# Row sums of a modulation product: a ones vector as the stationary operand in place of the moving one

**Profile.** The page is one execution under the profiler, slowest core; times in us unless marked ns, Lnnn a source line. Parts: engine busy times, 40 slices in busy tenths (PEclk is TensorE's granted clock), DMA queues, the critical chain, the costliest instruction groups (busy, mean ns, idle before and its releaser), DMA issues.

```text
span 2502.7 us, 33443 instructions
## 1 busy us (share of the span) xinstructions
PE 2482.8 (99%) x12605; PEld 2094.3 (84%) x12605; DVE 1889.6 (76%) x3358; ACT 1236.4 (49%) x1828; POOL 22.9 (1%) x39
## 2 busy tenths in 40 slices
PE   8999999999999999999999999999999999999999
PEld 7888888888888888878888869888888898888887
DVE  7888988898888888675555556666986767668865
ACT  4444444444444444445555456453455665544553
POOL 0000000000000000000000000000000000000000
PEclk9999999999999999999999999999999999999999
DMA  8787778777877786655545536444455544444554
GB/s 308 268 296 277 260 261 296 276 268 254 301 263 269 265 294 248 218 178 168 160 156 181 169 101 203 152 135 146 157 162 184 178 153 154 145 137 152 168 168 136
DMA packets 266545, 517.03 MB, mean 207 GB/s; under 512 B 16672, under 2 KB 21760, under 8 KB 265744
## 3 DMA queue, kind: packets, MB, share of 16 engines
q1 hardware_dynamic: 264144, 507.91, 59.6%
q0 software_dynamic: 1696, 6.47, 1.0%
q10 hardware_dynamic: 544, 0.52, 0.1%
HBM read 512.76 MB, written 2.10 MB: 206 GB/s over the span
## 4 chain that ended last, share of the span: by engine, by line
PE 88%; DVE 8%; issue 2%; ACT 2%; DMA 0%; DVEq 0%; SPq 0%; ACTq 0%
PE proj L590 14%; PE proj L592 14%; PE proj L591 14%; PE proj L1288 8%; PE proj L1290 8%; PE proj L1289 8%; PE scores L762 3%; DVE w_lo L1935 2%; DVE arena L2080 1%; PE proj L1280 1%; PE proj L1283 1%; PE proj L1282 1%; PE proj L630 1%; PE turn L769 1%; PE proj L621 1%
## 5 line engine op out<-in xcount | busy, mean ns | idle before, releaser
L1935 DVE TENSOR_TENSOR w_lo<-w_raw,w_hi 128x1024 fp32r<-128x1024 f32 (+1 forms) x739 | 896.4, 1221 | 278.8 <-ACT w_hi L1330 220.1
L1330 ACT ACTIVATE w_hi<-w_raw 128x1024 fp32r<-128x1024 f32 (+1 forms) x739 | 773.2, 1053 | 605.8 <-PE proj L592 368.8
L590 PE MATMUL proj<-w_hi,xt_lo 128*128 128x512 f32 x1628 | 648.8, 399 | 3.8 <-DVE w_lo L1935 3.7
L592 PE MATMUL proj<-w_hi,xt_hi 128*128 128x512 f32 x1628 | 635.3, 390 | 0.0
L591 PE MATMUL proj<-w_lo,xt_hi 128*128 128x512 f32 x1628 | 634.1, 389 | 0.0
L1288 PE MATMUL proj<-w_hi,xt_lo 128*128 128x512 f32 x976 | 395.6, 405 | 0.0
L1290 PE MATMUL proj<-w_hi,xt_hi 128*128 128x512 f32 x976 | 381.2, 391 | 0.0
L1289 PE MATMUL proj<-w_lo,xt_hi 128*128 128x512 f32 x976 | 380.5, 390 | 0.0
L590 PEld LDWEIGHTS proj<-w_hi,xt_lo 128*128 128x128 f32 x1628 | 306.0, 188 | 65.9 <-issue 4.2
L592 PEld LDWEIGHTS proj<-w_hi,xt_hi 128*128 128x128 f32 x1628 | 305.5, 188 | 65.5
L591 PEld LDWEIGHTS proj<-w_lo,xt_hi 128*128 128x128 f32 x1628 | 306.2, 188 | 59.9
(11 more groups left out here) (431 smaller groups left out, 2746.4 us busy)
## 6 DMA issues: line engine op xcount, KB each, us to landing
w_raw<-in_dsa_w_in_dram SPq DMA_DIRECT2D x159, 1024.0 KB, 7.4
w_raw<-in_w_in_dram SPq DMA_DIRECT2D x120, 1024.0 KB, 5.1
arena<-in_w_ada_dram SPq DMA_DIRECT2D x192, 512.0 KB, 6.0
w_raw<-in_w_out_dram SPq DMA_DIRECT2D x32, 1024.0 KB, 5.2
w_raw<-in_mla_w_in_dram SPq DMA_DIRECT2D x24, 1024.0 KB, 5.1
w_raw<-in_dsa_w_out_dram SPq DMA_DIRECT2D x16, 1024.0 KB, 5.0
w_raw<-in_mla_w_out_dram SPq DMA_DIRECT2D x16, 1024.0 KB, 5.0
w_raw<-in_mla_w_ukv_dram SPq DMA_DIRECT2D x8, 1024.0 KB, 5.5
```

The source lines that it names most:

```text
L590: mm(o, xt[1][:, k0 + kk, tok], WH[:, c % 2, k, 0:n], start=first, stop=False)
L592: ins = mm(o, xt[0][:, k0 + kk, tok], WH[:, c % 2, k, 0:n], start=False, stop=last)
L1330: A(hi[:, 2 * q:2 * q + 2, 0:n], RAW[:, c % 4, 2 * q:2 * q + 2, 0:n], ACT.Copy).then_inc(hi_made, 1)
L1935: V.tensor_tensor(lo[:, ks, 0:n], RAW[:, c % 4, ks, 0:n], hi[:, ks, 0:n].bitcast(F32), ALU.subtract).then_inc(lo_made, 1)
```

**Old kernel.**

| what | value |
|---|---|
| time, median of 3 | 2504.38 us |
| the three runs one by one | 2504.6, 2504.19, 2504.38 us |
| span of the profiled execution (no separate time of it is on record) | 2502.7 us |
| TensorE (PE) busy | 2482.8 us (99%), 12605 matmul instructions |
| VectorE (DVE) busy | 1889.6 us (76%) |
| ScalarE (ACT) busy | 1236.4 us (49%) |
| GpSimd (POOL) busy | 22.9 us (1%) |
| chain that ended last | PE 88%, DVE 8%, issue 2%, ACT 2% |
| granted TensorE clock | full (9 in all 40 slices) |
| DVE w_lo subtraction, 128x1024 | 739 times, mean 1221 ns |
| ACT w_hi rounding, 128x1024 | 739 times, mean 1053 ns |
| DVE accumulation of the modulation, 128x256 | 720 times, mean 479 ns |

**Computes.**

```python
c_act = jax.nn.silu(c)                       # (1, 2048)
for l in range(DEPTH):                       # 2 layers
    shift, scale, gate = jnp.split(c_act @ w_ada[l] + b_ada[l], 3, axis=-1)
    h = rms_norm_2(x, norm_w[l]) * (1.0 + scale[:, None, :]) + shift[:, None, :]
    ...
    x = x + gate[:, None, :] * y
```

**Modification.**

`columns` is gone. For each of the 24 groups, ScalarE rounds the accumulator to fp32r (`AHI`), VectorE subtracts to get the low part (`ALO`), and TensorE multiplies a 128x32 stationary operand of ones with both parts, 512 columns each, into the second turn bank (`join_rows`). ScalarE copies row 0 of the result to SBUF, and GpSimd starts a DMA that writes it to a row in DRAM. After the last group one DMA reads the 24 rows back as 96 rows of 128, one transpose in the MLA stage (slot 33) turns them into columns, and VectorE adds them to the bias there. The buffers lie where the constants of later stages used to be, so that those are loaded by GpSimd after the turn (`K_TRI` to `K_END`); the part of them that MLA needs was moved ahead in the table. A join is placed three slots after its last accumulation, and never at the slot of a Q or K transpose or the one ahead of it.

```diff
+BASES = [group_base(i, g) for i in range(DSA_ITERS) for g in range(GROUPS)]
 BUSY_SLOTS = {group_base(i, g) + d for i in range(DSA_ITERS) for g in range(GROUPS)
               for d in (-17, -16, -9, -8, -2, 0, 2, 4, 6, 8)}
 ADA_SLOTS = [s for s in range(8, DSA_HALVES - 4) if s not in BUSY_SLOTS]
 ADA_AT = [ADA_SLOTS[a * len(ADA_SLOTS) // ADA_PIECES] for a in range(ADA_PIECES)]
+ADA_GROUPS = DEPTH * ADA_COLS
+
+
+def ada_ends():
+
+    turns = {group_base(i, g) + d for i in range(DSA_ITERS) for g in range(GROUPS)
+             for at in (Q_TURN, K_TURN) for d in (at - 1, at)}
+    ends = []
+    for e in range(ADA_GROUPS - 1):
+        slot = ADA_AT[ADA_K * e + ADA_K - 1] + 3
+        while slot in turns:
+            slot += 1
+        ends.append(slot)
+    return ends + [group_base(DSA_ITERS - 1, 2) + 11]
+
+
+ADA_END = ada_ends()
+AT_ADA_ROWS = 33
 
 
...
 
+        with nc.sbuf_tensor("ada_rounded", [P, K_END], F32R) as ada_rounded:
+            ADR = ada_rounded
         CST = sb("constants", K_END)
+        ada_sums = nc.dram_tensor("ada_sums", [ADA_GROUPS, BW], F32, kind="Internal").ap()
+        AHI, ALO = ADR[:, K_TRI:K_TRI + BW], ADR[:, K_TRI + BW:K_TRI + 2 * BW]
+        AONES = ADR[:, K_TRI + 2 * BW:K_TRI + 2 * BW + 32]
+        AROW = CST[0:1, K_TRI + 2 * BW + 32:K_TRI + 3 * BW + 32]
+        AROWS = CST[:, K_TRI + 3 * BW + 32:K_TRI + 3 * BW + 160]
         IDENT = CST[:, K_ID:K_ID + 128]
         TRI = CST[:, K_TRI:K_TRI + 128]
...
@@ -796,39 +823,34 @@
                 mm(PV[:, 256:512], PTS[:, h, 128:256], vals(0), start=True, stop=False)
                 mm(PV[:, 256:512], PTS[:, h, 256:384], vals(1), start=False, stop=True).then_inc(S("diff_attended"), 1)
 
-            def columns(e, seen):
-
-                l, b = e // ADA_COLS, e % ADA_COLS
-                pe.wait_ge(ada_summed, e + 1)
-                pe.wait_ge(max_found, seen + 1)
-                for q in range(4):
-                    at = 384 + 48 * l + 4 * b + q
-                    ins = mm(SP[:, at:at + 1], ACC[:, e % 2, q * P:(q + 1) * P], ONES[:, 0:1], start=True, stop=True,
-                             skip_group_check=True)
-                ins.then_inc(ada_columned, 1)
+            def join_rows(e):
+
+                pe.wait_ge(ada_summed, 2 * e + 2)
+                pe.wait_ge(ada_copied, 2 * e)
+                mm(TP[1][0:32, :], AONES, AHI, start=True, stop=False)
+                mm(TP[1][0:32, :], AONES, ALO, start=False, stop=True).then_inc(ada_joined, 1)
+
+            def turn_rows():
+
+                pe.wait_ge(turn_lo, 2 + 28)
+                pe.wait_ge(ada_moved, 16 * ADA_GROUPS + 16)
+                nc.tensor.transpose(TP[1][:, 0:P], AROWS, IDENT).then_inc(ada_joined, 1)
 
             warm_up()
 
             def windows():
-
-                ends = 0
-
-                def summed(slot, seen):
-                    nonlocal ends
-                    while ends < DEPTH * ADA_COLS and ADA_AT[ADA_K * ends + ADA_K - 1] + 2 <= slot:
-                        columns(ends, seen)
-                        ends += 1
 
                 for i in range(DSA_ITERS):
                     for g in range(GROUPS):
                         a, B = 3 * i + g, group_base(i, g)
                         for src, what, at, done in ((QN, 0, Q_TURN, q_turned), (KN, 2, K_TURN, k_turned)):
                             yield B + at
+                            pe.wait_ge(ada_copied, 2 * sum(p < B + at for p in ADA_END))
                             pe.wait_ge(roped, a * 4 + what + 2)
                             if what == 0:
                                 pe.wait_ge(pt_copied, a * 4 + 1)
                                 if a == 0:
-                                    pe.wait_ge(S("ada_rows"), 1)
+                                    pe.wait_ge(tables_made, 3)
                             else:
                                 pe.wait_ge(qt_copied, a + 1)
                             for h in range(4):
...
-                            if k >= 4:
-                                summed(B + TICKS + 2 * k, 4 * a + 4)
-                summed(8 * DSA_HALVES, 48)
+
+            def ada_sums():
+
+                for e, slot in enumerate(ADA_END):
+                    yield slot
+                    q_before = sum(B + Q_TURN < slot for B in BASES)
+                    k_before = sum(B + K_TURN < slot for B in BASES)
+                    if q_before > k_before:
+                        pe.wait_ge(qt_copied, q_before)
+                    elif k_before > 0:
+                        pe.wait_ge(kt_copied, k_before)
+                    if e == ADA_GROUPS - 1:
+                        pe.wait_ge(turn_lo, 2 + 8 + 6)
+                    join_rows(e)
 
             def y_turns():
...
 
+            def ada_rounds():
+
+                for e in range(ADA_GROUPS):
+                    yield ADA_AT[ADA_K * e + ADA_K - 1] + 1
+                    act.wait_ge(ada_summed, 2 * e + 1)
+                    act.wait_ge(ada_joined, e)
+                    A(AHI, ACC[:, e % 2, :], ACT.Copy).then_inc(ada_copied, 1)
+
+            def ada_copies():
+
+                for e, slot in enumerate(ADA_END):
+                    yield slot + 1
+                    act.wait_ge(ada_joined, e + 1)
+                    act.wait_ge(ada_moved, 16 * e)
+                    A(AROW, TP[1][0:1, :], ACT.Copy).then_inc(ada_copied, 1)
+
             def y_turns():
...
                     own.sync()
-                    act.sem_inc(sin_made, 1)
+                    act.sem_inc(tables_made, 1)
                 if h == 7:
+                    own(A(AONES, ONES[:, 0:32], ACT.Copy))
+                    own.sync()
                     act.wait_ge(S("c_loaded"), 16)
-                    A(small[:, 48:64], small[:, 48:64], ACT.Silu).then_inc(c_ready, 1)
+                    A(small[:, 48:64], small[:, 48:64], ACT.Silu).then_inc(tables_made, 1)
...
             def low_half(c, q, n=BW):
 
...
@@ -2082,6 +2139,15 @@
                     dve.sem_inc(ada_used, 1)
                     if k0 == 14:
                         dve.sem_inc(ada_summed, 1)
+
+            def ada_lows():
+
+                for e in range(ADA_GROUPS):
+                    yield ADA_AT[ADA_K * e + ADA_K - 1] + 2
+                    dve.wait_ge(ada_copied, 2 * e + 1)
+                    own(V.tensor_tensor(ALO, ACC[:, e % 2, :], AHI.bitcast(F32), ALU.subtract))
+                    own.sync()
+                    dve.sem_inc(ada_summed, 1)
 
             def windows():
...
+                dve.wait_ge(tables_made, 2)
 
             def ada(slot):
 
                 for a in ada_pieces(slot):
                     e, k0 = a // ADA_K, 2 * (a % ADA_K)
-                    if k0 == 0 and e > 1:
-                        dve.wait_ge(ada_columned, e - 1)
                     dve.wait_ge(ada_loaded[a % 3], 16 * (a // 3) + 16)
                     for k in range(2):
                         for half in range(2):
...
+                    lows.upto(slot)
                     ada(slot)
-                if slot == DSA_HALVES + 16:
-                    dve.wait_ge(ada_columned, DEPTH * ADA_COLS)
-                    dve.wait_ge(S("ada_rows"), 1)
-                    own(V.tensor_tensor(ADC[:, 0:96], ADC[:, 0:96], SP[:, 384:480], ALU.add))
-                    own.sync()
-                    for l in range(LAYERS):
-                        sc = ADC[:, 48 * l + 16:48 * l + 32]
-                        own(V.scalar_tensor_tensor(out=sc, in0=sc, scalar=1.0, in1=ADC[:, 96 + 16 * l:112 + 16 * l],
-                                                   op0=ALU.add, op1=ALU.mult))
-                    own.sync()
                 if slot >= DSA_HALVES and slot % 2 and (slot - DSA_HALVES) // 2 in OUT_LAST:
...
                     yield up_start(i) + 2
+                    if i == 0:
+                        dve.wait_ge(ada_joined, ADA_GROUPS + 1)
+                        dve.wait_ge(tables_made, 3)
+                        own(V.tensor_tensor(ADC[:, 0:96], ADC[:, 0:96], TP[1][:, 0:96], ALU.add))
+                        own.sync()
+                        dve.sem_inc(ada_summed, 1)
+                        for l in range(LAYERS):
+                            sc = ADC[:, 48 * l + 16:48 * l + 32]
+                            own(V.scalar_tensor_tensor(out=sc, in0=sc, scalar=1.0, in1=ADC[:, 96 + 16 * l:112 + 16 * l],
+                                                       op0=ALU.add, op1=ALU.mult))
+                        own.sync()
                     rope_q(0)
                     yield up_start(i) + 6
...
 
-            pool.wait_ge(ada_columned, DEPTH * ADA_COLS)
-            spread(LNG, io["ln_g"][0], par_loaded)
-            spread(LNB, io["ln_b"][0], par_loaded)
+            for e in range(ADA_GROUPS):
+                if e == ADA_GROUPS - 1:
+                    pool.wait_ge(ada_summed, 2 * ADA_GROUPS)
+                    spread(LNG, io["ln_g"][0], par_loaded)
+                    spread(LNB, io["ln_b"][0], par_loaded)
```

(59 more changed lines are left out.)

**Effect.** The kernel now needs 1.6% more time.

| kernel | time, median | runs |
|---|---|---|
| before | 2504.41 us | 2504.19 to 2504.6 (4) |
| changed | 2546.2 us | 2544.34 to 2547.73 (4) |

The change makes the kernel 41.8 us slower: ratio 1.0164, 95% interval 1.0152 to 1.0176. The prediction was 2495.2 us, 0.4% faster.

A forecast was written before the change was run, and what follows sets the result against it. The prediction took TensorE to bound the stage, busy for 977.35 of 980 us. Its terms summed as 2504.4 - 10.2 (net TensorE work) + 1 (new waits) = 2495.2 us, range 2492 to 2500.

The forecast's parts named there:

- The saving on TensorE: TensorE, dilated layer: 21.4 us of old matmul groups removed, 11.0 us of joins and 0.2 us of transpose added, net -10.2 us.
- I allow 1 us of new waits on TensorE: TensorE: 1 us allowed for new waits, as the weight halves pass through VectorE and ScalarE in order.
- VectorE's 104 us of idle time over the layer: VectorE: some 104 of its 120.5 us of idle time were to remain after 16.6 us of added subtractions.
- The way to the other side: Handshakes between engines delay weight halves by 0.5 us or more per group, 12 us and more, about 2507 us; slower by over 0.2%: 0.05.
- The late constants and the final turn: Constants loaded late and rows turned into columns: tens of microseconds or more of room, counted as nothing.
- The row transfers: Transfers of the summed rows: tens of microseconds or more of room, counted as nothing.
- the sum of TensorE's prices: TensorE: -21.4 us for old groups, +11.0 for joins at 0.46 each, +0.2 for a transpose, together -10.2 us.

**Why the prediction was wrong.**

A half is one piece of the weight stream (two k-tiles of a chunk), a slot is a half's number, and every engine hangs its side work on slots; the join is the pair of matmuls with ones that sums an accumulator's rounded part and its low part.

**Main cause: the join stands on TensorE ahead of the place at which VectorE makes its operand.** The change lets TensorE ask for the low part right after weight half a + 3 (a: the slot of the last accumulation), while VectorE makes it behind weight half a + 5 and all the side work up to there. Whenever VectorE is less than two halves ahead, TensorE stands still although its next weights are ready. It did so 17 times, 36.5 us in all, up to 5.4 us at once, and each of these waits ended 0.15 to 0.17 us after VectorE had finished the low part. The two joins that the placing rule had put one slot further back did not wait. With the join two or four slots later and all work kept, the idle time before the joins is gone and the kernel takes 2502.2 us instead of 2546.2. With the join left where it was, but the low part and its subtraction left out, the join waits 1.8 us in all and the kernel takes 2492.2 us. A bare wait for VectorE at that slot, put into the kernel before with no arithmetic added, makes it 18.2 us slower (2523.3 against 2505.1 us). That the rest of the loss comes from the rounding and the subtraction, which make the signal later still, is argued and was not measured.

**Second part of the loss: the clock.** After seven of the waits, of 2.02 to 5.39 us, TensorE ran at half the clock for a while; matmuls that start 0.23 us apart elsewhere started 0.43 us apart. The mean granted clock was 0.995 of full, which is (1 - 0.995) x 2542.5 = 12.7 us of full-clock time, an upper bound for this part as some of it lies within the waits. Counted from the starts of the matmuls, six of the seven cost 1.6 to 1.8 us each; the seventh runs into matmuls of the attention scores and can't be counted so. The Trainium skill, "TensorE: Matmul & The Clock Gate", Part 1, says that idleness takes the array to 1.2 GHz and gives a spacing of 426.7 ns there for 512 columns; the 0.43 us of this trace agrees. For full clock it gives 215.7 ns, and here it is 0.23 us with a weight load ahead of each matmul; the measurement decides. Idle time (36.1 us more in the dilated layer), clock (12.7) and saved matmuls (-10.2) add up to 38.6 us, the span grew by 39.8.

**The saving on TensorE was sized about right.** The prediction took 0.89 us for an old group of four matmuls and 0.46 for a join, which with one transpose more makes -10.2 us in all. In a timeline of TensorE in the changed kernel, a join without a wait starts at 134.53 and the next projection matmul at 135.00, 0.47 us later:

```profile
134.30 0.39 PE L619 MATMUL proj<-w_hi,xt_hi 128*128 128x512 f32 x1
134.53 0.39 PE L830 MATMUL turn<-ada_rounded 128*32 128x512 f32 x1
134.76 0.40 PE L831 MATMUL turn<-ada_rounded 128*32 128x512 f32 x1
135.00 0.40 PE L617 MATMUL proj<-w_hi,xt_lo 128*128 128x512 f32 x1
```

With the join four slots later, half of its matmuls and no subtractions the kernel takes 2490.5 us against 2504.8, 14.3 less; the sum by the same prices is 10.2 + 5.5 = 15.7.

**The step that failed: "I allow 1 us of new waits on TensorE", argued from VectorE's 104 us of idle time over the layer.** Measured in its place were 36.5 us of idle time before the joins and up to 12.7 us of clock. The step failed twice.

1. It looked at the sum of idle time and not at the order. The page's share of busy time can't tell whether an operand comes in time; the slots in the code can. TensorE at a + 3 against VectorE at a + 2, which is behind half a + 5, needs a lead of two halves out of the four that the buffers can hold. The prediction never compared the two. The old groups asked, at slot a + 2 or later, only for the accumulation of slot a, behind half a + 3, and waited 1.1 us in all.
2. Even with the join late enough, VectorE's added 16.4 us are not free, although it is idle for over 100 us of the stage. With the join late, leaving out the subtractions, the sync behind each and the second matmul of the join gave back 11.7 us (2502.2 to 2490.5), of which the matmuls are 5.5 and the subtractions with their syncs 6.2. Less than half of that showed as idle time of TensorE (2.7 us); in what other form it was lost stays open. So with the waits cured the change gains 2.9 us (2502.2 against 2505.1) and not 10. ScalarE's waiting at the rounding is not the reason: with the rounding and subtraction two slots later it waits 0.3 us there instead of 68.5, and the time is 2503.3 us.

**The way to the other side was seen and mis-sized.** The prediction said that handshakes might hold up the weight halves by 0.5 us at each of 24 groups, ending at 2507 us. The wait was at the join itself and not for weight halves (over the whole kernel the wait for those is 4.5 us after and 3.7 before). It was 36.5 / 24 = 1.5 us a group, and the clock came on top. A chance of 0.05 for slower was far too low for a change that makes TensorE wait for a chain through two other engines 24 times.

**Counted as nothing, and rightly.** The late constants and the final turn: from the first transpose of the MLA stage to the end the kernels take 1403.5 and 1403.6 us. The row transfers lie ahead of that. With the join four slots later and no low part they are all there, and the kernel comes within 1.4 us of the sum of TensorE's prices, so they can't have cost much more than that.

**What to carry to other kernels.**

When engine X is to use a small operand of engine Y, write down behind which piece of Y's main stream it is made and behind which piece X asks for it. If Y has to be ahead by more than it is at its worst moment, X stands still, whatever Y's idle share over the stage is; moving the use two steps later was worth 44 us here. Work that is added to an engine with 12% of idle time was still paid for in part here, 6.2 us for 16.4.

**What the runs showed of the hardware.**

One short wait inside a stage in which TensorE is otherwise 99% busy can halve its clock. After the wait of 5.39 us in the changed kernel the matmuls start 0.40 to 0.43 us apart from 330.10 to 333.92 us, and from 334.21 again 0.23; beyond its 5.39 us it cost about 9 x 0.2 = 1.8 us. In the kernel before with a bare wait added, the two longest waits, of 4.33 and 2.82 us, were followed by the same 0.43 us. The clock can also fall when the work has already begun again. Timeline of TensorE in the kernel after, a wait of 2.34 us:

```profile
582.15 0.40 PE L830 MATMUL turn<-ada_rounded 128*32 128x512 f32 x1 [2.34 <-issue]
582.39 0.41 PE L831 MATMUL turn<-ada_rounded 128*32 128x512 f32 x1
582.63 0.39 PE L617 MATMUL proj<-w_hi,xt_lo 128*128 128x512 f32 x1
582.86 0.40 PE L618 MATMUL proj<-w_lo,xt_hi 128*128 128x512 f32 x1
583.10 0.54 PE L619 MATMUL proj<-w_hi,xt_hi 128*128 128x512 f32 x1
583.43 0.63 PE L617 MATMUL proj<-w_hi,xt_lo 128*128 128x512 f32 x1
583.86 0.63 PE L618 MATMUL proj<-w_lo,xt_hi 128*128 128x512 f32 x1
```

The first matmuls after it are 0.23 to 0.24 us apart, and from 583.43 on 0.43. The length of a wait alone does not decide it: in the same kernel one of 2.02 us (661.9) was followed by half clock, and one of 2.91 us (244.2) was not. A second one of 2.34 us (752.3), as long as the one above, was not followed by it either: its matmuls kept starting 0.22 to 0.24 us apart.
